# Expert weights fetched two units per transfer instead of one

**Profiler page.** One profiled execution on the slowest core, in us unless ns is written; L12 is line 12 of the kernel. 1 busy time (PEld: TensorE's weight loads), 2 busy tenths in 40 slices (PEclk: granted clock), 3 DMA queues, 4 the chain that ended last, 5 costly groups with the idle time before them and its releaser, 6 DMA issues.

```text
span 1380.7 us, 18006 instructions
## 1 busy us (share of the span) xinstructions
PE 1359.3 (98%) x6303; PEld 1131.1 (82%) x6303; DVE 1097.4 (79%) x935; ACT 913.9 (66%) x822; POOL 87.7 (6%) x71
## 2 busy tenths in 40 slices
PE   9999999999999999999999999999999999999997
PEld 7788888888788888888888888888888888888885
DVE  5655555479859889889888988988898898889886
ACT  5654433468556778677777867777786777768674
POOL 0000000038000000000000000000000000000400
PEclk9999999999989999999999999999999999999999
DMA  8544445460258999999999999999999999999993
GB/s 319 196 161 183 185 187 194 166 213 1 92 223 330 372 374 357 400 378 353 407 380 374 364 399 375 351 400 382 374 367 394 375 349 400 390 366 379 356 398 148
DMA packets 62241, 428.45 MB, mean 310 GB/s; under 512 B 7041, under 2 KB 7425, under 8 KB 12290
## 3 DMA queue, kind: packets, MB, share of 16 engines
q1 hardware_dynamic: 58320, 414.35, 77.0%
q0 software_dynamic: 3600, 13.11, 2.9%
q10 hardware_dynamic: 290, 0.57, 0.1%
HBM read 420.14 MB, written 7.86 MB: 310 GB/s over the span
## 4 chain that ended last, share of the span: by engine, by line
PE 90%; DVE 6%; ACT 2%; DMA 1%; issue 1%; DVEq 0%; SPq 0%; ACTq 0%
PE bank L1204 25%; PE bank L1206 25%; PE bank L1205 25%; DVE bank L900 3%; PE bank L1683 3%; PE bank L1639 2%; PE bank L1222 2%; PE bank L1609 1%; PE bank L1608 1%; PE bank L1612 1%; DVE w_lo L730 1%; ACT w_hi L408 1%; DMA raw<-trunk_dram 1%; PE bank L1669 0%; PE bank L1660 0%
## 5 line engine op out<-in xcount | busy, mean ns | idle before, releaser
L1170 DVE TENSOR_TENSOR w_lo<-raw,w_hi 128x2048 fp32r<-128x2048 f32 x192 | 428.9, 2285 | 38.4 <-ACT w_hi L695 38.2
L1204 PE MATMUL bank<-w_hi,xT_hi 128*128 128x512 f32 (+1 forms) x1144 | 448.3, 392 | 0.1
L1206 PE MATMUL bank<-w_hi,xT_lo 128*128 128x512 f32 (+1 forms) x1144 | 442.5, 387 | 0.0
L1205 PE MATMUL bank<-w_lo,xT_hi 128*128 128x512 f32 (+1 forms) x1144 | 442.2, 387 | 0.0
L695 ACT ACTIVATE w_hi<-raw 128x2048 fp32r<-128x2048 f32 x192 | 351.3, 1912 | 12.6 <-DMA raw<-experts_dram 12.6
L736 DVE TENSOR_TENSOR w_lo<-raw,w_hi 128x2048 fp32r<-128x2048 f32 x144 | 321.8, 2283 | 15.5 <-ACT w_hi L414 15.5
L414 ACT ACTIVATE w_hi<-raw 128x2048 fp32r<-128x2048 f32 x144 | 267.2, 1942 | 11.6 <-DMA raw<-experts_dram 9.2
L1206 PEld LDWEIGHTS bank<-w_hi,xT_lo 128*128 128x128 f32 x1144 | 214.8, 188 | 44.1
L1204 PEld LDWEIGHTS bank<-w_hi,xT_hi 128*128 128x128 f32 x1144 | 215.0, 188 | 41.8 <-DVE w_lo L730 0.5
L1205 PEld LDWEIGHTS bank<-w_lo,xT_hi 128*128 128x128 f32 x1144 | 215.2, 188 | 41.6
L1204 PE MATMUL bank<-w_hi,hT_hi 128*128 128x512 f32 x472 | 183.6, 389 | 0.0
(11 more groups left out here) (261 smaller groups left out, 1070.8 us busy)
## 6 DMA issues: line engine op xcount, KB each, us to landing
raw<-experts_dram SPq DMA_DIRECT2D x336, 1024.0 KB, 7.3
raw<-trunk_dram SPq DMA_DIRECT2D x54, 1024.0 KB, 5.0
y_rows<-y_out POOLq DMA_DIRECT2D x11, 512.0 KB, 4.5
raw<-trunk_dram SPq DMA_DIRECT2D x2, 512.0 KB, 7.3
xn_rows<-xn POOLq DMA_DIRECT2D x2, 512.0 KB, 3.1
out_dram<-raw SPq DMA_DIRECT2D x4, 256.0 KB, 2.1
raw<-bands_dram SPq DMA_DIRECT2D x1, 768.0 KB, 9.0
h<-x_in_dram ACTq DMA_DIRECT2D x1, 512.0 KB, 5.0
```

What stands on the lines that cost most here:

```text
L1170: dve.tensor_tensor(w_lo[:, s, :], raw_at(m % RING), w_hi[:, s, :].bitcast(F32), ALU.subtract).then_inc(lo_split, 1)
L1204: pe.matmul(dst, a_hi, b_hi, start=first, stop=False)
L1205: pe.matmul(dst, a_hi, b_lo, start=False, stop=False)
L1206: return pe.matmul(dst, a_lo, b_hi, start=False, stop=last)
```

**Timings so far.**

- time, median of 3 (lowest to highest): 1381.36 us (1379.51 to 1382.13)
- profiled execution: time, span: 1382.33 us, 1380.7 us
- busy: PE, DVE, ACT: 1359.3, 1097.4, 913.9 us
- one step of the expert loop (six units): 16.8 us
- expert transfers: 336 of 1024 KB, median 7.3 us from issue to landing
- the same in 1300 to 1350 us: 16, median 10.5 us
- ACT waits for expert transfers, 700 to 1000 us: 0.6 us, once
- the same, 1300 to 1350 us: 12.6 us, 14 times, longest 3.0 us

**Task.**

```python
def moe_swiglu(h, w_router, w_gate, w_up, w_down):
    """Top-2-of-8 expert SwiGLU; gates = softmax over the selected logits."""
    ...
    y = jnp.zeros_like(hf)
    for e in range(N_EXPERTS):
        y = y + comb[:, e:e + 1] * swiglu(hf, w_gate[e], w_up[e], w_down[e])
    return y.reshape(bsz, s, d)
```

**Change tried.** From the second step of the first item on, SyncE fetches two neighbouring units by one transfer into two neighbouring raw slots (0 and 1, 2 and 3, 4 and 5). It waits until both slots are released, and both units are announced by the semaphore of the even slot. The trunk's units and the first six of the first expert still come one by one.

```diff
+        def raw_pair(s):
+            return raw[:, s * UNIT:(s + 2) * UNIT].rearrange("p (u n) -> p u n", u=2)
+
+        def lands_on(s, alone=False):
+            return s if alone else s - s % 2
...
             with sp.Fori(1, STEPS) as r:
-                for j in range(RING):
-                    sp.wait_ge(lo_split, r * RING + (TRUNK_UNITS + j - RING + 1))
-                    sp.dma_start(raw_at(j), experts[r * RING + j, :, :]).then_inc(landed[j], 16)
+                for j in range(0, RING, 2):
+                    sp.wait_ge(lo_split, r * RING + (TRUNK_UNITS + j - RING + 2))
+                    sp.dma_start(raw_pair(j), experts[bass.ds(r * RING + j, 2), :, :].rearrange("u p n -> p u n")).then_inc(landed[j], 16)
...
                 with sp.Fori(0, STEPS) as r:
-                    for j in range(RING):
-                        sp.wait_ge(lo_split, item_base(i) + r * RING + (j - RING + 1))
-                        sp.dma_start(raw_at(j), experts[e * ITEM_UNITS + r * RING + j, :, :]).then_inc(landed[j], 16)
+                    for j in range(0, RING, 2):
+                        sp.wait_ge(lo_split, item_base(i) + r * RING + (j - RING + 2))
+                        sp.dma_start(raw_pair(j), experts[bass.ds(e * ITEM_UNITS + r * RING + j, 2), :, :].rearrange("u p n -> p u n")).then_inc(landed[j], 16)
...
             def split_item(i, units):
                 for m in units:
-                    act.wait_ge(landed[m % RING], i * (16 * STEPS) + 16 * (trunk_in_slot[m % RING] + m // RING + 1))
+                    s = lands_on(m % RING, alone=isinstance(i, int) and m < RING)
+                    act.wait_ge(landed[s], i * (16 * STEPS) + 16 * (trunk_in_slot[s] + m // RING + 1))
...
                         m = 3 + j
                         s = m % RING
-                        act.wait_ge(landed[s], i * (16 * STEPS) + n * 16 + 16 * (trunk_in_slot[s] + m // RING + 1))
+                        b = lands_on(s)
+                        act.wait_ge(landed[b], i * (16 * STEPS) + n * 16 + 16 * (trunk_in_slot[b] + m // RING + 1))
```

**After the run.** Slower: a run takes 2.0% more time than it did.

| | before | after |
|---|---|---|
| time, median (lowest to highest) | 1380.7 us (1379.5 to 1382.1, 4 runs) | 1409.1 us (1403.5 to 1411.9, 4 runs) |
| ratio, 95% interval | | 1.020 (1.018 to 1.022) |
| profiled execution: time, span | 1382.3, 1380.7 us | 1407.9, 1406.2 us |
| expert transfers, issue to landing, median | 7.3 us (1 MB) | 9.5 us (2 MB) |

The change costs 28.4 us by the medians, and 25.5 us between the two profiled spans, which are what the rows can explain.

What follows compares the result with a forecast made beforehand. The prediction took TensorE to bound the kernel in the expert stage. It added one 3.1 us stall in the last item to 1381.4 us, giving 1384.5 us (stated as 1384.4 us), range 1380.6 to 1389.5 us.

Steps and rivals of the forecast that it cites:

- TensorE bounds the expert stage, and nothing can be gained: Expert stage: TensorE is busy all the time and its work can't shrink; fewer transfers help only a core that waits.
- A pair is late by held issue and joint landing, and that is the whole effect: Expert transfers: first unit issued only when VectorE releases the second, landed only with the second; only a resulting stall changes time.
- A pair needs "some 7.3 us to land", so in a steady step its slot 2 comes only some 3 us late: Steady loop, slots 2 and 3: issued at 811.6 us, landed at 819, while ScalarE wants slot 2 at 816.4.
- VectorE's lag hides the delay, and "seven items lose nothing": Steady loop: ScalarE is done at about 821 us, just when VectorE gets there, so seven items lose 0 us.
- One stall of 3.1 us beside the last gathers: Last item: slots 2 and 3 both come at 1320.9 us, hT_lo at 1325.8, so TensorE's down projection stalls 3.1 us once.
- A stall costs its own length: Last item: the 3.1 us stall of TensorE was added to the time as 3.1 us, with nothing for the clock.

**Why the prediction was wrong.**

The forecast was 1384.4 us, slower; the kernel took 1409.1 us. The direction was right, the size was not. The main cause of the loss is that the weights come late, since both units of a pair are issued only when the second slot is free and taken only when both have landed: these two delays alone, on transfers of 1 MB, took the kernel to 1408.5 us. The step of the forecast that failed above all is that the first seven of the eight items lose nothing by it. Counting the items from 0, TensorE stood still for 12.4 us at the starts of items 1 to 7 in the trace after (1.7 us of it in item 7, the last), with three half-clock stretches behind these stalls.

- **TensorE bounds the expert stage, and nothing can be gained**: right. It was busy 880.00 of 880 us in 430 to 1310 us before, and 867.44 us after.
- **A pair is late by held issue and joint landing, and that is the whole effect**: right. Transfers of 1 MB, with both units of a pair issued on the release of the second slot and taken after both landings, took 1408.5 us (ratio 1.018, 1.012 to 1.024): the 2 MB transfer in itself costs nothing that shows in that interval. This is the main cause: the two delays together use up the slack of the six-slot ring. With 1 MB transfers issued late but taken one by one the kernel took 1383.4 us, with transfers issued as before but taken only when both had landed 1383.8 us.
- **A pair needs "some 7.3 us to land", so in a steady step its slot 2 comes only some 3 us late**: wrong, and the first step that failed, though by itself it cost nothing in the steady step. I took the median of a 1 MB transfer for a 2 MB one. The trace after has 9.5 us in the median. The shortest between 430 and 1300 us was 7.4 us against 4.7 us before, 2.7 us more. For the pair of slots 2 and 3, whose units are split in two different bursts of ScalarE, the trace after shows the burst's start at 816.2 us and ScalarE's start on slot 2 at 830.9 us, 14.6 us later, after a wait of 5.5 us; the forecast had the pair landed 819 - 807.4 = 11.6 us after the burst's start. The Trainium skill, page "DMA: Bandwidth & Descriptors", section "Anatomy of one DMA — SWDGE (gpsimd) path", gives, for transfers issued by GpSimd, a fixed 2.0 us and the bytes at 436 GB/s, by which 2 MB is an estimated 6.8 us. These come from SyncE; the shortest here was 7.4 us and the median 9.5 us, and the measured times decide.
- **VectorE's lag hides the delay, and "seven items lose nothing"**: wrong, and the larger miss. The argument was made for the steady step alone, where VectorE has time to spare (busy 29.51 of 35 us before the change), and there it held: none of TensorE's stalls between 430 and 1310 us lies in a steady step. It was not made for an item's start. There VectorE was busy 34.21 of 35 us before the change: besides its subtractions it works on the new rows (2.2 us) and writes the old item's result (0.7 us). It idled 4.0 us in one go in the same stretch after the change, waiting for late weights, and TensorE stopped for 2.6 us. Over the starts of items 1 to 7 that made 12.4 us of stalls, where I had 0. Fetching the changed kernel's units 6 and 7 singly gave 1406.8 us: the next pair was then the late one. With both delays on 1 MB transfers, 1408.5 us, shifting the pairs by one unit so that no pause falls inside a pair gave 1393.5 us, and pairing only from unit 12 of each item on 1393.7 us. So an item's start is part of the loss, not all of it; how the rest divides stays open.
- **One stall of 3.1 us beside the last gathers**: right in mechanism for one stall, too small in all. With one delay alone the stalls there were 2.7 us (2.4 of it on `hT_lo`, the low part of the turned hidden block) or 3.0 us (all on `hT_lo`), where I had put it. After the change they were 5.1 us: 2.4 us on `hT_lo`, and 1.4 and 1.3 us on `w_lo` for pairs ahead of it, for which the forecast had no stall.
- **A stall costs its own length**: an unspoken step, and wrong. After four stalls of 2.0 to 2.6 us the granted clock was 0.50 (1.2 GHz) for 3.4 us, an estimated 1.7 us each, 6.8 us in all, more than a quarter of the loss between the profiled spans.

The terms for those spans are 12.4 + 5.1 + 6.8 = 24.3 of 25.5 us. Two slips in the forecast change nothing: its sum is 1384.5 us where its last line has 1384.4, and VectorE is 4.4 us into its three subtractions, not 4.6.

**What to carry to other kernels.**

Two small delays of the same buffer are not priced one by one: here 3.0 and 3.4 us alone made 28 us together, since each alone fitted into the slack of items 1 to 7 and both did not. Reckon the slack at the tightest place of the loop nest, an outer iteration's start with extra work on the engine that frees the buffers, and not in the inner loop; the windows view over that stretch shows it (34.21 of 35 us busy, beside 29.51 in a steady one). Before making transfers of 1 MB longer, see whether a core waits for them at all. The Trainium skill, "DMA: Bandwidth & Descriptors", section "Rules for kernel authors", asks for at least 1 MiB per transfer for bandwidth, and for an early issue with a late wait for overlap. Here the first was met before the change, and the change gave up part of the second; 2 MB moved the weights no faster (377 GB/s before, 369 after in 430 to 1310 us).

**What the runs showed of the hardware.**

A stall need not be long to cost the clock: stalls of 2.0, 2.0, 2.6 and 2.4 us were each followed by 3.4 us at 0.50, and those of 1.3 to 1.7 us in the same stage of the same trace by none. The length of the stall alone doesn't decide it. With both delays on 1 MB transfers one stall of 2.2 us was followed by none, with the issue held alone one of 2.4 us, and with the joint landing alone one of 3.0 us (granted clock 1.00 over 1320.7 to 1327 us). Nor is the stretch always 3.4 us: with pairs only from unit 12 on, a stall of 3.8 us was followed by 5.7 us at 0.50.

The stream of weights sagged where it had little queued. DMA view of the kernel after, 896 to 930 us in 40 slices of 0.85 us:

```profile
GB/s 376 405 443 414 308 87 58 135 173 366 434 414 414 395 241 183 328 376 453 414 414 386 453 434 434 386 376 164 96 231 357 443 453 405 414 337 395 424 414 443
```

It falls to 58 GB/s at about 901 us, when only the end of one pair is under way (issued at 893.3 us, landed 10.2 us later), and needs some 3 us to come back above 360; the pair issued at 901.28 us took 11.18 us. The kernel before has such a dip too (29 GB/s at about 892 us), and no stall followed. How much of the 9.5 us is queueing and how much this sag was not separated.
